# Second feed-forward network one pass later, with its residual and scaled input kept in memory

**Profiler page.** One profiled execution on the slowest core, in us unless ns is written; L12 is line 12 of the kernel. 1 busy time (PEld: TensorE's weight loads), 2 busy tenths in 40 slices (PEclk: granted clock), 3 DMA queues, 4 the chain that ended last, 5 costly groups with the idle time before them and its releaser, 6 DMA issues.

```text
span 2601.2 us, 37507 instructions; the slowest of 8 cores (2579.2 to 2601.2 us)
## 1 busy us (share of the span) xinstructions
PE 2409.1 (93%) x12988; PEld 1097.4 (42%) x12988; DVE 1227.8 (47%) x2283; ACT 995.7 (38%) x1457; POOL 236.7 (9%) x206
## 2 busy tenths in 40 slices
PE   4677987988999999999999999999999999989897
PEld 1243433433444444444444444444444444434343
DVE  2663543453435544374435554474435554373334
ACT  4533332333424254244424254244424254223443
POOL 0000000100301030100301030100300030000130
PEclk8888989999999999999999999999999999989998
DMA  8999997579474436545474436544474436424352
GB/s 280 303 197 272 219 172 180 175 165 216 147 236 160 170 133 206 195 151 174 145 232 167 170 126 209 192 150 174 148 229 171 170 123 215 153 90 138 138 165 98
DMA packets 103029, 465.22 MB, mean 179 GB/s; under 512 B 11584, under 2 KB 11968, under 8 KB 70848
## 3 DMA queue, kind: packets, MB, share of 16 engines
q1 hardware_dynamic: 72144, 379.33, 44.1%
q0 software_dynamic: 8096, 24.77, 7.6%
q10 hardware_dynamic: 22608, 58.73, 6.9%
HBM read 445.62 MB, written 58.72 MB: 194 GB/s over the span
## 4 chain that ended last, share of the span: by engine, by line
PE 83%; DMA 7%; DVE 4%; ACT 3%; issue 2%; ACTq 0%; SPq 0%; DVEq 0%; POOLq 0%
PE psum L436 43%; PE psum L449 21%; PE psum L415 8%; PE psum L551 4%; DMA sb_hT<-wpack 3%; PE psum L567 2%; DMA sb_wslots<-wscratch 2%; PE psum L404 1%; DMA sb_wslots<-wpack 1%; DVE sb_R L1393 1%; ACT sb_wslots L1028 1%; DMA wscratch<-sb_wslots 1%; DVE sb_R L1704 1%; PE psum L597 1%; DMA sb_pooled<-s5c 0%
## 5 line engine op out<-in xcount | busy, mean ns | idle before, releaser
L436 PE MATMUL psum<-sb_hnF,sb_wslots 128*128 128x512 bf16 x5632 | 1288.8, 385 | 26.7 <-DVE sb_hid L1393 15.1
L436 PEld LDWEIGHTS psum<-sb_hnF,sb_wslots 128*128 128x128 bf16 x5632 | 551.6, 99 | 705.7 <-issue 73.9
L449 PE MATMUL psum<-sb_hid,sb_wslots 128*128 128x512 bf16 x2816 | 626.0, 384 | 42.1 <-DMA sb_wslots<-wpack 17.9
L1393 DVE TENSOR_TENSOR sb_hid<-sb_silu_t,psum 128x512 bf16<-128x512 f32 x352 | 242.0, 688 | 732.1 <-PE psum L436 602.2
L449 PEld LDWEIGHTS psum<-sb_hid,sb_wslots 128*128 128x128 bf16 x2816 | 277.1, 99 | 385.9 <-issue 64.2
L932 ACT ACTIVATE sb_silu_t<-psum 128x512 f32<-128x512 f32 x352 | 210.1, 597 | 361.2 <-PE psum L436 336.5
L901 ACT ACTIVATE sb_sqF<-sb_hT 128x512 bf16<-128x512 f32 x200 | 122.0, 626 | 559.5 <-DVE sb_hT L1445 553.9
L1445 DVE SCALAR_TENSOR_TENSOR sb_hT<-psum,sb_hT 128x512 f32<-128x512 f32 x128 | 88.5, 691 | 434.2 <-PE psum L449 434.2
L2061 POOL TENSOR_TENSOR sb_R<-sb_R,sb_rstdE 128x512 f32<-128x512 f32 x56 | 80.9, 1445 | 1072.2 <-DVE sb_R L1634 1072.2
L415 PE MATMUL psum<-sb_hnM,sb_wslots 128*128 128x512 bf16 x744 | 167.9, 379 | 0.6 <-ACT sb_R L965 0.4
L551 PE MATMUL psum<-sb_yT,sb_wslots 128*128 128x512 bf16 x512 | 115.7, 379 | 1.1 <-DMA sb_wslots<-wscratch 1.1
(11 more groups left out here) (135 smaller groups left out, 1649.6 us busy)
## 6 DMA issues: line engine op xcount, KB each, us to landing
sb_wslots<-wscratch SPq DMA_DIRECT2D x211, 1024.0 KB, 5.5
sb_wslots<-wscratch SPq DMA_DIRECT2D x112, 704.0 KB, 4.2
sb_yT<-x SPq DMA_DIRECT2D x112, 256.0 KB, 7.5
sb_hT<-wpack SPq DMA_DIRECT2D x17, 1024.0 KB, 13.4
sb_hT<-x ACTq DMA_DIRECT2D x64, 256.0 KB, 5.9
out<-sb_hT ACTq DMA_DIRECT2D x64, 256.0 KB, 4.2
wscratch<-wpack POOLq DMA_DIRECT2D x15, 1024.0 KB, 32.7
wscratch<-sb_wslots ACTq DMA_DIRECT2D x13, 1024.0 KB, 12.1
```

The costliest lines, as they stand in the source:

```text
L436: ins = pe.matmul(up_bank(m, second), lhsT=slot_of(blk)[:, o:o + 128], rhs=hnF[:, k, :], start=k == 0, stop=k == 7)
L449: ins = pe.matmul(dn_bank(dt_), lhsT=slot_of(blk)[:, k * 128:(k + 1) * 128], rhs=hid[:, k, :], start=k == 0, stop=k == NM - 1)
L1393: return dve.tensor_tensor(out=o, in0=a, in1=b, op=op)
```

**Starting point.**

| what | value |
|---|---|
| time, median of 3 runs | 2612.43 us (2604.01 to 3016.48) |
| profiled execution, time | 2602.76 us |
| its span (slowest core, core 1) | 2601.2 us |
| PE (matmul) busy | 2409.1 us, 93%, 12988 instructions |
| VectorE busy | 1227.8 us, 47% |
| ScalarE busy | 995.7 us, 38% |
| GpSimd busy | 236.7 us, 9% |
| mean granted TensorE clock, core 1 | 0.969 |
| DMA moved | 465.22 MB, mean 179 GB/s |
| chain that ended last | PE 83%, DMA 7%, VectorE 4%, ScalarE 3% |

**Computes.**

```python
h = x
h = h + 0.5 * swiglu(rmsnorm(h, g1), w1, w3, w2)          # "first network", d_ff 2816
z = rmsnorm(h, gm) @ w_in                                 # the mixer starts
y_ssm  = s5_mixer(z[..., :512], ...)                      # state carried along the tokens
y_pool = pool_mixer(z[..., 512:], ...)                    # windows of 2, 4, 8, 16 tokens
y = concat([rmsnorm(y_ssm, gs), rmsnorm(y_pool, gp)])
h = h + y @ w_out                                         # the mixer ends
h = h + 0.5 * swiglu(rmsnorm(h, g2), v1, v3, v2)          # "second network", d_ff 2816
gate = sigmoid(rmsnorm(h, gg) @ w_ple_gate)
emb  = rmsnorm(p @ w_ple_proj, ge)
h = h + gate * emb
out = rmsnorm(h, gf)
```

**Modification.** F2 of a block runs one pass later: the order becomes F1(0), F1(1), F1(2), F2(0), F1(3), F2(1), ... F2(5), F2(6), F2(7). Because the residual buffer and `hnF` are needed by other blocks in between, the residual after the mixer goes to `kept_h` and the scaled input (now written to `e_bf`) to `kept_hn` in HBM, and both are fetched again for F2; `late(v)` says which of the two buffers takes the fetched residual. The mixers of blocks 0 and 1 now lie beside one pass each (F1(1), F1(2)), those of blocks 2 to 7 are spread over two. The squares of the pool, mixer and final norms in `back` are first added by fours on VectorE, so that TensorE's summing matmuls number 1, 1 and 2 in place of 4, 4 and 8. The casting DMAs that went straight into slots are gone; all go through scratch, spaced over passes one to four. The input of block 2 is read ahead into the space of `e_bf`.

```diff
+    kept_h = nc.dram_tensor("kept_h", [NWIN, 128, 8, W], F32, kind="Internal").ap()
+    kept_hn = nc.dram_tensor("kept_hn", [NWIN, 128, 8, W], BF16, kind="Internal").ap()
-    ffns = [(0, 1), (1, 1)]
+    ffns = [(0, 1), (1, 1), (2, 1)]
     for i in range(n_win):
         ffns.append((i, 2))
-        if 1 <= i + 1 and i + 2 < n_win:
-            ffns.append((i + 2, 1))
+        if i + 3 < n_win:
+            ffns.append((i + 3, 1))
+    def late(v):
+        return (v + 1) % 2 if v < n_win - 2 else v % 2
...
     (each engine's order of passes)
     ffn(1, 1, front_back(0))
+    ffn(2, 1, front_back(1))
     for i in range(LAST - 1):
         ffn(i, 2, front(i))
-        ffn(i + 2, 1, back(i + 1))
-    ffn(LAST - 1, 2, front_back(LAST))
+        ffn(*ffns[fq[(i, 2)] + 1], back(i + 2))
     ffn(LAST, 2, last_embeds())
...
     (TensorE: sums, in back)
+            def sum_pool_pairs(w):
+                begin_sum(("pool", w))
+                pe.wait_ge(pool_pair, 2 * (w - 1))
+                add_up(sqF, 0, 1).then_inc(s_full, 1)
+            def sum_ssm_pairs(w):
+                begin_sum(("ssm", w))
+                pe.wait_ge(ssm_pair, 2 * (w - 1))
+                add_up(sqM, 0, 1).then_inc(s_full, 1)
+            def sum_fin_pairs(v):
+                add_up_fours(("fin", v), sqF, fin_pair, 4 * v)
...
     (VectorE)
+            def pool_squares(w, j):
+                for k in (2 * j, 2 * j + 1):
+                    dve.wait_ge(*freed(("W", w, k)))
+                add_pair(sqF, j, pool_pair)
+            def ssm_squares(w):
+                dve.wait_ge(yg_sq, 4 * w + 4)
+                add_pair(sqM, 0, ssm_pair)
+                add_pair(sqM, 1, ssm_pair)
+            def fin_squares(v, j):
+                dve.wait_ge(fin_sq, 8 * v + 2 * j + 2)
+                add_pair(sqF, j, fin_pair)
             def ffn2_norm(w, k):
                 if k == 0:
                     dve.wait_ge(rt_F, rf_nr[("f2", w)])
-                scaled(hnF[:, k, :], hT[:, w % 2, k, :], cols[:, C_FFN2 + k:C_FFN2 + k + 1], rstdF).then_inc(hnF_ready, 1)
+                    if 0 < w < LAST:
+                        dve.wait_ge(hn_out, 16 * w)
+                dst, done = (hnF, hnF_ready) if w == LAST else (e_bf, hn_ready)
+                scaled(dst[:, k, :], hT[:, w % 2, k, :], cols[:, C_FFN2 + k:C_FFN2 + k + 1], rstdF).then_inc(done, 1)
...
     (GpSimd: casting DMAs, each behind a network tile; 52 tiles are a pass)
-            casts_behind((29, "glu"), (34, "wout0"), (39, "wout1"), (44, "f2_up0"), (48, "f2_up1"),
-                         *[(50 + 4 * j, "f2_up%d" % j) for j in range(2, UPS)], (98, "proj"))
+            casts_behind((44, "glu"), (50, "wout0"), (56, "wout1"), (62, "f2_up0"))
+            x_squares(2)
+            casts_behind((78, "f2_up1"), (88, "f2_up2"), (98, "f2_up3"), *[(82 + 6 * j, "f2_up%d" % j) for j in range(4, 11)],
+                         (145, "proj"), (148, "f2_dn0"), (152, "f2_dn1"), (156, "f2_dn2"), (158, "f2_dn3"), (160, "f2_dn4"))
...
                 if i == 0:
-                    for key in cast_in:
-                        cast_to_slot(key)
-                    cast("gate0", "gate1")
+                    casts_behind((174, "f2_dn5"), (176, "f2_dn6"), (178, "f2_dn7"), (182, "gate0"), (186, "gate1"))
...
     (the queue that loads the weights)
+            def put_away_h(w):
+                sp.wait_ge(*freed(("O", w, 7)))
+                sp.dma_start(out=kept_h[w], in_=hT[:, w % 2, :, :]).then_inc(h_out, 16)
+            def put_away_hn(w):
+                sp.wait_ge(hn_ready, 8 * (w + 1))
+                sp.dma_start(out=kept_hn[w], in_=e_bf[:]).then_inc(hn_out, 16)
+            def fetch_h(v):
+                sp.wait_ge(h_out, 16 * (v + 2))
+                sp.wait_ge(hn_ready, 8 * (v + 2))
+                sp.dma_start(out=hT[:, late(v), :, :], in_=kept_h[v]).then_inc(h_in, 16)
+            def fetch_hn(v, q):
+                sp.wait_ge(*up_full(q, NM - 1, 1))
+                sp.wait_ge(hn_out, 16 * (v + 1))
+                sp.dma_start(out=hnF[:], in_=kept_hn[v]).then_inc(hn_in, 16)
```

More of the change, by code:

```diff
@@ L22 @@
 NSLOT = 4
-UPS = 11
 SLOT = 4096
@@ L147, in build_program @@
     number_front(0)
+    number_x(2)
     number_back(0)
+    number_front(1)
+    number_back(1)
     for i in range(LAST - 1):
-        number_front(i + 1)
-        number_x(i + 2)
+        number_front(i + 2)
+        if i + 3 < n_win:
+            number_x(i + 3)
         number_embed(i)
-        number_back(i + 1, i)
-    number_front(LAST)
-    number_back(LAST)
+        number_back(i + 2, i)
     number_ple_norm(LAST - 1)
@@ L194, in build_program @@
     direct_nr = {key: b for b, key in enumerate(direct)}
-    cast_in = [("f2_up%d" % j, 0) for j in range(UPS, 11)] + [("f2_dn%d" % d, 0) for d in range(8)]
     slot_level, level = {}, [0] * NSLOT
     for n, key in enumerate(loads):
-        if key not in direct_nr and key not in cast_in:
+        if key not in direct_nr:
             level[n % NSLOT] += 16
@@ L315, in build_program @@
         w_in = [sem("w_in%d" % s) for s in range(NSLOT)]
-        w_fill = [sem("w_fill%d" % k) for k in range(len(cast_in))]
+        h_out = sem("h_out")
+        h_in = sem("h_in")
+        hn_ready = sem("hn_ready")
+        hn_out = sem("hn_out")
+        hn_in = sem("hn_in")
         stage_in = [sem("stage_in%d" % t) for t in range(3)]
@@ L336, in build_program @@
         yn = sem("yn")
+        pool_pair = sem("pool_pair")
+        ssm_pair = sem("ssm_pair")
+        fin_pair = sem("fin_pair")
         o_sq = sem("o_sq")
@@ L432, in ffn @@
                         for k in range(8):
-                            if m == 0 and second == 0:
-                                pe.wait_ge(hnF_ready, 8 * q + k + 1)
+                            if m == 0 and second == 0 and f == 1:
+                                pe.wait_ge(hnF_ready, 8 * w + k + 1)
+                            elif m == 0 and second == 0 and w == LAST:
+                                pe.wait_ge(hnF_ready, 8 * n_win + k + 1)
+                            elif m == 0 and second == 0 and k == 0:
+                                pe.wait_ge(hn_in, 16 * (w + 1))
                             o = (((m % 2) * 2 + second) * 8 + k) * 128
@@ L701, in front_back @@
                     yield
+                    if w == 0 and pair == 1:
+                        sum_x(2)
                     yield
@@ L823, in back @@
                 yield
-                sum_fin(v)
                 yield
-                sum_ssm(w)
+                sum_fin_pairs(v)
+                yield
+                sum_ssm_pairs(w)
                 yield
@@ L1008, in chunk_state @@
             def chunk_state(w, q4):
-                if q4 == 0 and 0 < w < LAST:
+                if q4 == 0 and w >= 2:
                     act.wait_ge(pool_ready, w + 1)
@@ L1108, in front_back @@
                     gelu_sq(w, qq)
+                    if w == 0 and qq == 3:
+                        root(("x", 2), rstdE, rt_E, 1.0 / D)
                     yield
@@ L1229, in back @@
                 ple_tanh(v, 3)
+                root(("pool", w), rstdF, rt_F, 1.0 / 512)
                 yield
@@ L1443, in ffn @@
                         dve.wait_ge(x_back[dt_], 16 * (w + 1))
-                    h = hT[:, w % 2, dt_, :]
+                    elif w == LAST - 1:
+                        dve.wait_ge(x_back[dt_], 16 * (n_win + 1))
+                    elif w < LAST - 1 and dt_ == 0:
+                        dve.wait_ge(h_in, 16 * (w + 1))
+                    h = hT[:, w % 2 if f == 1 else late(w), dt_, :]
                     dve.scalar_tensor_tensor(out=h, in0=dn_bank(dt_), scalar=0.5, in1=h, op0=ALU.mult, op1=ALU.add).then_inc(d_done, 1)
@@ L1629, in gate_norm @@
                 for k in ks:
-                    scaled(hnM[:, k, :], hT[:, v % 2, k, :], cols[:, C_GATE + k:C_GATE + k + 1], rstdM).then_inc(hnM_ready, 1)
+                    scaled(hnM[:, k, :], hT[:, late(v), k, :], cols[:, C_GATE + k:C_GATE + k + 1], rstdM).then_inc(hnM_ready, 1)
             def gated(v, m):
@@ L1678, in x_norm @@
             def x_norm(xw, k):
-                if k == 0:
+                src, rstd = (xr2, rstdE) if xw == 2 else (xr, rstdF)
+                if k == 0 and xw == 2:
+                    dve.wait_ge(rt_E, 1)
+                elif k == 0:
                     dve.wait_ge(rt_F, rf_nr[("x", xw)])
                 dve.wait_ge(xr_in[k % 4], 16 * (4 * (xw - 1) + 3 + k // 4))
-                scaled(hnF[:, k, :], xr[:, k % 4, :], cols[:, C_FFN1 + k:C_FFN1 + k + 1], rstdF).then_inc(hnF_ready, 1)
+                scaled(hnF[:, k, :], src[:, k % 4, :], cols[:, C_FFN1 + k:C_FFN1 + k + 1], rstd).then_inc(hnF_ready, 1)
             def scan_in(w, part):
@@ L1773, in front_back @@
                 yield
-                for _ in range(4):
+                for j in range(4):
+                    if w == 1:
+                        ffn2_norm(0, 2 * j)
+                        ffn2_norm(0, 2 * j + 1)
```

(65 more changed lines are left out.)

109 lines of the change are left out of this document (61 added, 48 removed).

**Estimate beforehand.** TensorE bounds the kernel once under way. Reordering 54 us, sums 15 and second pass 8 off, less 5 back for stalls, make about 72 off: 2540 us against 2612.43, range 2505 to 2580.

**Outcome.** About level: a run takes 0.43% less time than it did.

The change gains little: the ratio to the kernel before is 0.9957, 95% interval [0.9938, 0.9976], where 0.972 had been forecast (2540 against 2612.43 us). The profiled execution took 2595.01 us.

The account below looks back on a forecast made before the run.

Parts of the forecast that it names:

- 42 us: Third pass of the kernel before, a second network with a front half: taken as 179 us, becoming a cheap 137 us pass.
- the third pass at 175 us: New third pass, first network with whole mixer: 169 us from the fifteenth pass's price, 175 allowed with casts and copies.
- a second-network pass with a front half at 137 us, six times: After the change, the second network's passes with a mixer's front half number six, each at 137 us.
- the DMA share is 0.5 there: Copies of residual and scaled input add traffic, but DMA has room; 5 us given back for stalls.
- 186 us turned into 155: Fifteenth pass, 2236 to 2422 us with a whole mixer, becomes a back-half pass of 155 us.
- its next network waiting for that mixer's norm at the end: End of the old fifteenth pass: priced only to its last mixer product, 2405 less 2236, 169 us.
- The second pass: 8 us off: Second pass, 188 us, loses half its casts and the wait for a norm behind it: 8 us less.
- The sums: 15 us: Final, pool and mixer sums: 12 fewer matmuls in each of six passes at 0.216 us each, 15 us less.
- The reason that I had named for ending at about 2610 us: Casts and copies saturate the queues, two passes stretch 25 us each; about 2610 us; within 2% had chance 0.17.
- the slowdown of the back halves: In the 2610 us case, VectorE's new pair sums hold up the hidden product in each back half by 3 us.

**Why the prediction was wrong.**

**The outcome and its main cause.** 72 us off were forecast (2540 us); the change gained 0.43%, ratio 0.9957, [0.9938, 0.9976], about 11 us. The main cause is that the casting DMAs of the second network's weights, moved on by the change into its third and fourth pass, fill the DMA engines together with the weight loads and the new copies of residual and scaled input. The DMA share is 0.79 and 0.90 there, a 1 MB block of weights lands after 17.6 us where 5.6 is the kernel's median, and TensorE waits 40 us for weights. With fifteen of the casts taken out of the changed kernel these two passes fell from 207 + 165 = 372 us to 179 + 140 = 319 (one core against another; on core 0 alone from 377), a block landed after 7.7 us, and the kernel took 0.9809 of the kernel before.

**What the casts do not explain.** The kernel before gains from the same cut too: without those casts it took 0.9849, and its second and third pass lost 12 and 19 us. By the median of cores 0 to 3 the change is worth 16 us with the casts (2603 to 2587) and 27 us with them out of both kernels (2566 to 2539), still far from 72. Most of the rest had been booked, as 42 us, on the third pass of the kernel before, which was slow for its casts (without them it took 146 us) and had been cut 16 us too early. These medians compare runs on different chips, and the ratios by the slowest core, 0.9849 and 0.9809, cannot tell the two orders apart, so 27 us is an estimate.

**The failed step: the third pass at 175 us, "with casts and set-aside copies in the background".** They were not in the background; it took 207 us. I priced this pass by the late pass with a whole mixer, whose DMA share is 0.35, and carried the price over to a stretch where casts run. A closer likeness was at hand: the second pass of the kernel before, also a first network with a whole mixer, ran beside casts at a share of 0.91 and took 201 us. Without the casts the third pass took 179 us, near the 175, but this is in part luck. Of the late pass's 183 us I had left out the last 17 as a wait that the new place would not have (they are mostly work, see below), and the 6 us that I added for casts and copies covered a part of them.

**The second failed step: a second-network pass with a front half at 137 us, six times.** Five came at 138, but the first, now the fourth pass, took 165, just what it had taken as the third pass of the kernel before. The same casts act on it: in the kernel before, too, this pass fell from 165 to 146 us without them, and in the changed kernel from 165 to 140. They act in another way, though. In the kernel before eight casts go straight into the weight slots, and TensorE waits for these transfers themselves (us in total, times, longest; third pass):

```profile
PE psum L449 <- DMA sb_wslots<-wpack: 17.9, 4, 6.9
```

In the changed kernel no cast goes into a slot, and TensorE waits 14.5 us for plain loads that land late beside the casts. Moving the pass later did not help, because its casts moved with it. I had read the stall's cause correctly in the old trace and then dropped it from the sum.

**The copies: "the DMA share is 0.5 there".** Right for the steady passes, which took 151 and 138 us with the copies whole and with them cut to slivers. Wrong for the third and fourth, which I had not looked at for this: with the copies cut the two took 182 and 154 us, 36 less. The costs overlap, for with casts and copies both cut they took 318 us, against 319 without the casts alone. Issuing the copies from ScalarE in place of the loading queue won nothing (ratio 0.997, [0.9947, 0.9993]; 214 and 175 us). One wait on a copy stands in the trace of the changed kernel: ScalarE, before it may write the embedding, waited for the scaled input to leave the buffer (us in total, times, longest; fourth pass), and TensorE stood 7.3 us behind it.

```profile
ACT sb_e_bf L1022 <- DMA kept_hn<-sb_e_bf: 14.2, 1, 14.2
```

The copy's size does not make this wait: with it cut to 64 columns (16 KB) ScalarE still waited 14.6 us and TensorE 8.1. Without the casts the wait is gone, with the copies whole.

**The fifteenth pass: 186 us turned into 155.** Right in what replaces it, 155 us. But the time I took off its old price, "its next network waiting for that mixer's norm at the end", was hardly such a wait. The seventeen us from 2405 to 2422 are mostly matmuls. Of 7.2 us of idle time 2.5 stand before that norm's sum (squares in sb_hnM), and 4.7 before the sum over the residual after the second network (squares in sb_sqF):

```profile
2405.03 3.62 PE L551 MATMUL psum<-sb_yT,sb_wslots 128*128 128x512 bf16 x16
...
2411.36 0.38 PE L404 MATMUL psum<-sb_hnM,sb_onesb 128*128 128x512 bf16 x1 [2.50 <-DVE sb_hnM L1393]
2411.68 4.91 PE L449 MATMUL psum<-sb_hid,sb_wslots 128*128 128x512 bf16 x22
...
2421.53 0.58 PE L404 MATMUL psum<-sb_sqF,sb_onesb 128*128 128x512 bf16 x1 [4.72 <-DVE sb_sqF L1393]
```

**A border set too early.** I cut between the second and the third pass at 441 us, ahead of the second's last products; the third really begins at 457. So 179 us were 165, and the gain from making it an ordinary front-half pass was never 42 us but 28 at most. The second pass, said to be 188, was 201; the first two together were forecast at 433 us, which is 449 at the right border, and took 444, from 457.

**The second pass: 8 us off, for half of its casts and the wait for a norm behind it.** The 13 us came, but not there: the second pass took 201 us before and 205 after, though its DMA share fell from 0.91 to 0.73, and it now holds one wait of 18.3 us for weights. It is the first pass that went from 256 to 239 us; 16.5 us of TensorE's waits for weights cast by ScalarE are gone from it, and three of its five casting DMAs with them. So this term was near by luck. That fewer casts shortened the first pass, and why one load came late in the second, was not tested.

**The sums: 15 us.** Right in kind and near in size: the eleven passes that hold the six back halves took 1598 us with the sums by fours and 1617 with the sums put back on TensorE, 19 us. For 72 matmuls that is 0.26 us each, where I had taken 0.216. They are the whole gain: by the median of cores 0 to 3 the kernel with the new order of passes and the old sums took 2611 us, 8 more than the kernel before. Its ratio by the slowest core, 1.0151, [1.0024, 1.0278], says the same of the sign, with too wide an interval for the size.

**The balance.** Before, after, us: first two passes 457, 444; whole mixer beside one pass 183, 207; first second-network pass 165, 165; eleven steady passes 1617, 1599; the rest 179, 179. That is -13 +24 +0 -18 +0, about -7, and the spans differ by 7.7 (2601.2, 2593.5). The reason that I had named for ending at about 2610 us, casts and copies saturating the queues and stretching two passes by 25 us each, is what happened (by 32 and 28); its weight in the forecast was too small, and the slowdown of the back halves that it came with did not occur (154 us before, 151 now).

**What to carry to other kernels.**

When a change moves a stage of work to another place in the order, move its background traffic along in the forecast, and price the new place by a stretch with the same kind of DMA traffic: a pass measured at a DMA share of 0.35 without casts says little of one at 0.8 with them, while the pass measured beside casts, 201 us, was near the 207 that came. Where a slow stage is slow for transfers that belong to it (here the first use of weights and their casts), reordering carries the cost with it; the sum must show those transfers gone, not only the stage moved. Set the borders of a pass at the first instruction of the next on every row of the sum, or a difference of borders passes for a gain.

**What the runs showed of the hardware.**

- A megabyte written by a casting DMA (f32 to bf16) cost more than twice what one moved by a plain one did. From 444 to 816 us of the changed kernel 15.99 MB on q0 took 32.3% of the engines, 372 x 0.323 / 15.99 = 7.5 us per MB; 56.87 MB on q1 took 51.0%, 3.3 us per MB. As a cast reads two bytes for each that it writes, an estimate from the same numbers is 3.8 us per MB read.
- Neither the GB/s of a stretch nor its DMA share alone told of crowding. The third pass of the changed kernel moved 177 GB/s at a share of 0.79 and TensorE idled 40 us; the fourth pass without the casts moved 227 GB/s at 0.77 and TensorE idled 1. What differed is the time to landing of a 1 MB load: 18.0 us in the first, 6.7 in the second.
- Idle time of TensorE came with a lower granted clock, and so cost twice. In the third pass the granted clock was 0.91 and the matmuls took 166.78 us; with the casts gone and the idle time down from 40 to 18 us the clock was 0.96 and the same matmuls took 160.82. So of the 28 us that came off, 6 are the clock's (core 6 against core 0). In the fifth and sixth pass, with under 1 us of idle time each, it is 1.00.
- The costs of two streams on the same DMA engines did not add up: taking the casts off these two passes gave 53 us, the copies 36, both 54.
